# One pipeline by token tile for the scan's finishing, the output projection and the routing

### What is the reference?

```python
# x (1024, 1024); y: the two scan directions summed, per head of 64 channels
y = ys[:, 0] + jnp.flip(ys[:, 1], axis=0)
mean = jnp.mean(y, axis=-1, keepdims=True)
var = jnp.mean(jnp.square(y - mean), axis=-1, keepdims=True)
y = (y - mean) * lax.rsqrt(var + RW_GN_EPS) * ln_g + ln_b
o_rw = (y + bonus).reshape(B, T, C_RW) * g            # g = sigmoid(gd) @ g2
...
o = jnp.concatenate([o_rw, o_da], axis=-1)            # 512 + 512 channels
h = h + o @ w_out
m = rmsnorm(h, norm_ffn_g)
logits = m @ w_router + b_router                      # 32 experts
vals, idx = lax.top_k(logits, 4)
gates = softmax(vals)
h = h + moe(m, ids, gates)
```

### Which lines change?

`finish_rwkv` is gone as a block. Its work is done inside `mix_out_and_route` by token tile (128 tokens by 512 channels) and goes straight into the SBUF tile that the product with `w_out` reads. The affine step moves from VectorE to four ScalarE instructions per tile. The product of a tile is split in two halves of 512 columns, with the turning of the tile before between them. There is one PSUM buffer for the product in place of two. `w_out` is loaded during attention. The places of the last token tile are scattered in the expert block, where two reads of `row_token` are replaced by two small stores to SBUF. The product stays fp32.

```diff
-def finish_rwkv(nc, k, y, bonus, gate_in, g2, ln_g, ln_b, oT, w_out, wo, wo_loaded):
...
+            sp.dma_start(wo[:], w_out.rearrange("(n p) e -> p n e", p=P)).then_inc(wo_loaded, 16)
...
+        rounds = range(-2, NT + 3)
+        A = Steps(" ".join(sum([
+            on(r - 1, "sq root") + on(r + 2, "yroot") + on(r + 1, "aff0 aff1 aff2 aff3")
+            + on(r - 2, "exp") + on(r - 1, "mTa mTb") for r in rounds], [])))
+        V = Steps(" ".join(["expertf", "basef"] + sum([
+            on(r - 1, "h") + on(r + 2, "ysum ymean ymeand ycent ysq yvar") + on(r - 1, "inv m")
+            + on(r - 2, "logit max idx idf neg hot0 hot1 hot2 hot3 mask count inve gate") + on(r + 1, "bon gated")
+            + on(r + 2, "yinv ynorm") + on(r - 3, "rank turned only to place prod dest cast") for r in rounds], [])))
+        M = Steps(" ".join(sum([
+            on(r, "mix0") + on(r - 1, "turn") + on(r, "mix1") + on(r - 2, "rank") + on(r - 1, "logit") + on(r + 2, "ygate yturn")
+            for r in rounds], [])))
...
+            def load_y(t):
                 s = t % DEEP
-                sp.dma_start(ot[s][:], oT_v[:, :, rows(t)]).then_inc(loaded[s], 16)
-                sp.dma_start(xt[s][:], x[rows(t), :]).then_inc(loaded[s], 16)
-            load(0)
+                if t >= DEEP:
+                    sp.wait_ge(pes, M(f"yturn.{t - DEEP}"))
+                sp.dma_start(yf[s][:], y[0][rows(t), :]).then_inc(y_in[s], 16)
+                sp.dma_start(yb[s][:], y[1][rows(t), :]).then_inc(y_in[s], 16)
+            def load_o(t):
+                s = t % DEEP
+                if t >= DEEP:
+                    sp.wait_ge(pes, M(f"mix1.{t - DEEP}"))
+                sp.dma_start(bv[s][:], bonus_v[:, :, rows(t)]).then_inc(o_in[s], 16)
+                sp.dma_start(oc[s][:, RW_TILES:ND, :], oT_v[:, :, rows(t)]).then_inc(o_in[s], 16)
+            def load_x(t):
+                if t >= DEEP:
+                    sp.wait_ge(dves, V(f"h.{t - DEEP}"))
+                sp.dma_start(xt[t % DEEP][:], x[rows(t), :]).then_inc(x_in[t % DEEP], 16)
...
+            for r in rounds:
+                if on_tile(r - 1):
+                    norm(r - 1)
+                if on_tile(r + 2):
+                    y_root(r + 2)
+                if on_tile(r + 1):
+                    affine(r + 1)
+                if on_tile(r - 2):
+                    weigh(r - 2)
+                if on_tile(r - 1):
+                    store(r - 1)
+                if on_tile(r - 1):
+                    copy_turned(r - 1)
...
+            def y_root(t):
+                act.wait_ge(dves, V(f"yvar.{t}"))
+                line(f"yroot.{t}", nc.scalar.activation(yst[t % 2][:, 2, :], yst[t % 2][:, 1, :], ACT.Sqrt,
+                                                        bias=k.eps[:, 2:3], scale=1.0 / HEAD))
+            def affine(t):
+                act.wait_ge(pes, M(f"yturn.{t}"))
+                if t >= DEEP:
+                    act.wait_ge(pes, M(f"mix1.{t - DEEP}"))
+                for c in range(RW_TILES):
+                    line(f"aff{c}.{t}", nc.scalar.activation(
+                        oc[t % DEEP][:, c, :], yp[:, c * P:(c + 1) * P], ACT.Identity, bias=gains[:, 1, c:c + 1],
+                        scale=gains[:, 0, c:c + 1]))
...
+            def center(t):
+                f, b = yf[t % DEEP], yb[t % DEEP]
+                dve.wait_ge(y_in[t % DEEP], t // DEEP * 32 + 32)
+                line(f"ysum.{t}", tt(f[:], f[:], b[:], ALU.add))
+                line(f"ymean.{t}", nc.vector.tensor_reduce(yst[t % 2][:, 0, :], heads(f), AX.X, ALU.add))
+                line(f"ymeand.{t}", nc.vector.tensor_scalar(yst[t % 2][:, 0, :], yst[t % 2][:, 0, :], 1.0 / HEAD, None,
+                                                            ALU.mult))
+                line(f"ycent.{t}", tt(heads(f), heads(f), wide(t, 0), ALU.subtract))
+                line(f"ysq.{t}", tt(b[:], f[:], f[:], ALU.mult))
+                line(f"yvar.{t}", nc.vector.tensor_reduce(yst[t % 2][:, 1, :], heads(b), AX.X, ALU.add))
+            def norm_y(t):
+                f = yf[t % DEEP]
+                dve.wait_ge(acts, A(f"yroot.{t}"))
+                line(f"yinv.{t}", nc.vector.reciprocal(yst[t % 2][:, 2, :], yst[t % 2][:, 2, :]))
+                line(f"ynorm.{t}", tt(heads(f), heads(f), wide(t, 2), ALU.mult))
+            def norm(t):
+                s = t % 2
+                dve.wait_ge(acts, A(f"root.{t}"))
+                line(f"inv.{t}", nc.vector.reciprocal(st[s][:, 0:1], st[s][:, 1:2]))
+                line(f"m.{t}", nc.vector.scalar_tensor_tensor(out=mt[s][:], in0=ht[s][:], scalar=st[s][:, 0:1],
+                                                              in1=gb[:], op0=ALU.mult, op1=ALU.mult))
+            def gate_y(t):
+                s = t % DEEP
+                first = oc[s][:, 0:RW_TILES, :]
+                dve.wait_ge(acts, A(f"aff{RW_TILES - 1}.{t}"))
+                dve.wait_ge(o_in[s], t // DEEP * 32 + 32)
+                line(f"bon.{t}", tt(first, first, bv[s][:], ALU.add))
+                line(f"gated.{t}", tt(first, first, gp[:].rearrange("p (n t) -> p n t", t=P), ALU.mult))
...
+            for r in rounds:
+                if r == 1:
+                    dve.wait_ge(once, 48)
+                if on_tile(r - 1):
+                    add_x(r - 1)
+                if on_tile(r + 2):
+                    center(r + 2)
+                if on_tile(r - 1):
+                    norm(r - 1)
+                if on_tile(r - 2):
+                    choose_experts(r - 2)
+                if on_tile(r + 1):
+                    gate_y(r + 1)
+                if on_tile(r + 2):
+                    norm_y(r + 2)
+                if on_tile(r - 3):
+                    tell_places(r - 3)
...
+            def mix(t, h):
+                s = t % DEEP
+                pe.wait_ge(dves, V(f"gated.{t}"))
+                pe.wait_ge(o_in[s], t // DEEP * 32 + 32)
+                if t:
+                    pe.wait_ge(dves, V(f"h.{t - 1}"))
+                for n in range(ND):
+                    last = nc.tensor.matmul(hp[:, half(h)], oc[s][:, n, :], wo[:, n, half(h)],
+                                            start=(n == 0), stop=(n == ND - 1))
                 last.then_inc(pes, 1)
...
+            def turn_y(t):
+                if t:
+                    pe.wait_ge(dves, V(f"gated.{t - 1}"))
+                for c in range(RW_TILES):
+                    last = nc.tensor.matmul(gp[:, c * P:(c + 1) * P], g2s[:, c * P:(c + 1) * P], gin[:, rows(t)],
+                                            start=True, stop=True)
+                last.then_inc(pes, 1)
+                pe.wait_ge(dves, V(f"ynorm.{t}"))
+                for c in range(RW_TILES):
+                    last = nc.tensor.transpose(yp[:, c * P:(c + 1) * P], yf[t % DEEP][:, c * P:(c + 1) * P], k.ident[:])
+                last.then_inc(pes, 1)
+            pe.wait_ge(early_once, 64)
             pe.wait_ge(wo_loaded, 16)
+            for r in rounds:
+                if r == 1:
+                    pe.wait_ge(once, 48)
+                if on_tile(r):
+                    mix(r, 0)
+                if on_tile(r - 1):
+                    turn(r - 1)
+                if on_tile(r):
+                    mix(r, 1)
+                if on_tile(r - 2):
+                    count(r - 2)
+                if on_tile(r - 1):
+                    logits(r - 1)
+                if on_tile(r + 2):
+                    turn_y(r + 2)
...
+            for q in range(TOP_K):
+                pool.indirect_dma_start(row_token, bass.IndirectOffsetOnAxis(ap=there[:, NT - 1, q:q + 1], axis=0),
+                                        token[:, NT - 1:NT], None).then_inc(scattered, 16)
+            for h in range(2):
+                pool.dma_start(xg[0:1, h * HALF:(h + 1) * HALF], m[0:1, h * HALF:(h + 1) * HALF]).then_inc(tail_stored, 16)
+            pool.wait_ge(tail_stored, 32)
             pool.wait_ge(scattered, 16 * NT * TOP_K)
-            for n in range(2):
-                pool.dma_start(idx[:], row(row_token, 0, P)).then_inc(tail_stored, 16)
-                pool.wait_ge(tail_stored, n * 16 + 16)
...
-            differential_attention(nc, k, zT, da_q_norm_g[0], da_k_norm_g[0], da_lq1[0], da_lk1[0], da_lq2[0],
-                                   da_lk2[0], da_subln_g[0], oT, row_token)
             with nc.sbuf_tensor("wo", [P, ND, D], F32) as wo, nc.semaphore("wo_loaded") as wo_loaded:
-                finish_rwkv(nc, k, y, bonus, gate_in, rw_g2[0], flat(rw_ln_g[0]), flat(rw_ln_b[0]), oT,
-                            w_out[0], wo, wo_loaded)
-                mix_out_and_route(nc, k, x, oT, wo, wo_loaded, norm_ffn_g[0], w_router[0], b_router[0], h1, m,
-                                  chosen, gates, placed, counted, row_token, scattered)
+                differential_attention(nc, k, zT, da_q_norm_g[0], da_k_norm_g[0], da_lq1[0], da_lk1[0], da_lq2[0],
```

(164 more changed lines are left out.)

78 lines of the change are left out of this document (26 added, 52 removed).

### Where does the old version spend its time?

One profiled execution on the slowest core, in us unless ns is written; L12 is line 12 of the kernel. 1 busy time (PEld: TensorE's weight loads), 2 busy tenths in 40 slices (PEclk: granted clock), 3 DMA queues, 4 the chain that ended last, 5 costly groups with the idle time before them and its releaser, 6 DMA issues. The chain is left out here.

```text
span 3706.0 us, 63751 instructions
## 1 busy us (share of the span) xinstructions
PE 3102.3 (84%) x22858; PEld 2137.7 (58%) x22859; DVE 1891.4 (51%) x2668; ACT 1269.7 (34%) x1794; POOL 457.3 (12%) x638
## 2 busy tenths in 40 slices
PE   6999233999999958837738999999998999999977
PEld 4888121888888746623424555555555666666656
DVE  4111686444444437851234655645555656656655
ACT  3111231344343337711213233423333444444421
POOL 3100232121111100000120100111010000000021
PEclk9999655999999969967858999999999999999989
DMA  5331233333333311043126767656767899999973
GB/s 170 102 102 62 77 139 133 101 116 100 101 102 113 129 39 41 7 137 129 57 77 248 258 219 270 236 204 214 273 227 269 303 345 332 336 347 343 326 300 139
DMA packets 399866, 669.28 MB, mean 181 GB/s; under 512 B 44492, under 2 KB 148632, under 8 KB 398744
## 3 DMA queue, kind: packets, MB, share of 16 engines
q1 hardware_dynamic: 345912, 530.22, 41.0%
q0 software_dynamic: 30032, 68.48, 5.6%
q10 hardware_dynamic: 23856, 69.74, 5.2%
HBM read 549.01 MB, written 119.30 MB: 180 GB/s over the span
## 5 line engine op out<-in xcount | busy, mean ns | idle before, releaser
L1962 DVE TENSOR_TENSOR wrest<-wslot,whigh 128x2048 fp32r<-128x2048 f32 x264 | 586.8, 2285 | 10.7 <-ACT whigh L1879 10.0
L1879 ACT CAST whigh<-wslot 128x2048 fp32r<-128x2048 f32 x264 | 483.8, 1900 | 1.4 <-issue 1.4
L2173 PE MATMUL hc<-wslot,aTt 128*128 128x512 f32 x1024 | 455.9, 598 | 0.0
L2173 PEld LDWEIGHTS hc<-wslot,aTt 128*128 128x128 f32 x1024 | 186.8, 190 | 233.1 <-issue 212.6
L2121 PE MATMUL hc<-whigh,xparts 128*128 128x512 f32 x544 | 220.3, 405 | 0.0
L2123 PE MATMUL hc<-whigh,xparts 128*128 128x512 f32 x544 | 212.9, 391 | 0.0
L2122 PE MATMUL hc<-wrest,xparts 128*128 128x512 f32 x544 | 212.8, 391 | 0.0
L663 ACT COPY N<-pb 128x256 f32<-128x256 f32 x288 | 107.3, 373 | 275.8 <-PE pb L793 256.2
L2129 PE MATMUL hc<-whigh,xparts 128*128 128x512 f32 x480 | 194.1, 404 | 0.0
L1883 ACT ACTIVATE sig<-glu 128x512 f32<-128x512 f32 (+1 forms) x80 | 50.6, 632 | 411.9 <-DVE glu L1974 340.9
L2130 PE MATMUL hc<-whigh,xparts 128*128 128x512 f32 x480 | 187.5, 391 | 0.0
(11 more groups left out here) (399 smaller groups left out, 5963.1 us busy)
## 6 DMA issues: line engine op xcount, KB each, us to landing
wslot<-in_w SPq DMA_DIRECT2D x192, 2048.0 KB
expert_out<-zeros ACTq DMA_DIRECT2D x15, 2048.0 KB, 7.6
scan_ops<-res SPq DMA_DIRECT2D x8, 2048.0 KB, 8.1
opt<-scan_ops SPq DMA_DIRECT2D x64, 256.0 KB, 3.2
expert_out<-yo ACTq DMA_DIRECT2D x64, 256.0 KB, 7.3
win<-in_w_in SPq DMA_DIRECT2D x27, 512.0 KB, 4.1
zT<-z POOLq DMA_DIRECT2D x27, 512.0 KB, 3.0
byhead<-scan_ops SPq DMA_DIRECT2D x128, 64.0 KB, 2.9
```

Of the source, the lines that this page charges most:

```text
L1879: nc.scalar.copy(part_of(w_high[c], h), part_of(w[c], h)).then_inc(high_made, 1)
L1962: nc.vector.tensor_tensor(part_of(w_rest[c], h), part_of(w[c], h), part_of(w_high[c], h), ALU.subtract).then_inc(rest_made, 1)
L2173: return nc.tensor.matmul(hc[c][:], aT[:, q, :], w[c][:, q, :], start=False, stop=(q == ND - 1))
```

### How fast was the old version?

| | |
|---|---|
| time, median of 3 runs | 3713.54 us (3708.17 to 3715.39) |
| the profiled execution's own time | 3707.52 us |
| its span | 3706.0 us |
| granted TensorE clock, mean | 0.909 |
| TensorE busy | 3102.3 us (84%) |
| VectorE busy | 1891.4 us (51%) |
| ScalarE busy | 1269.7 us (34%) |
| GpSimd busy | 457.3 us (12%) |
| DMA, mean | 181 GB/s |

### What was predicted before the run?

The prediction took no engine to be full where the change acts, the blocks waiting on one another; 66 + 34 + 6 + 6 = 112 us saved gave 3601 us, 8 times in 10 between 3583 and 3628.

### What happened to the run time?

Run time went down by 2.8%.

| | before | after |
|---|---|---|
| time, median | 3712.57 us (4 runs, 3708.17 to 3715.39) | 3608.95 us (4 runs, 3605.88 to 3613.52) |
| profiled execution's own time | 3707.52 us | 3605.88 us |
| its span | 3706.0 us | 3604.4 us |
| TensorE clock granted, mean | 0.909 | 0.920 |

The ratio is 0.9723, 95% interval 0.9706 to 0.9740: 103.6 us less. The timeline after answers to the earlier trace rows; the residual add shown is the last of eight.

A forecast was written before the change was run, and what follows sets the result against it.

The forecast's parts named there:

- Head: First load of the finishing block to first product with w_out: needs one finished token tile, starts about 19 us in, 66 us saved.
- Rounds: First product to last residual add: halved product covers the 6.7 us wait; seven rounds of 20.5 us, 34 us saved.
- Tail: Last residual add to last cast of places: last tile turned without waiting for the previous tile's places, 6 us saved.
- Change of block: Last cast of places to expert plan: last scatter leaves the block end, about 6 of 15.6 us saved.
- The experts behind should keep their time: Expert stage behind the expert plan: its time was to stay the same, with no term in the sum.
- Slower by chained waits: Rival for the rounds: product, add, norm, gate and next product in line, some 36 us a round, 3731 us; slower 0.03.

### Why the prediction held: two errors of 20 us that cancelled

The forecast was 3601 us (3583 to 3628), measured were 3608.95. The main cause of the outcome is the merged pipeline: the stretch from the finishing's first load to the expert plan fell from 321.8 to 195.6 us, 126 us less, and the stretch behind the plan gave 20 us of that back. The total came out 8 us from the forecast because two misses of 20 us had opposite signs; that is luck.

- **Head, 66 us forecast, 64.3 measured: right in the idea and in the sum, but both terms of the sum were off.** The product no longer waits for the whole of the scan's output to be finished, stored and loaded again, and it starts 21.1 us after the first load, not 85.4. The forecast let VectorE begin after 10.6 us, as before, and gave two tiles of work some 9 us. VectorE began after 3.8 us, and the work took 17.3; that these two errors cancelled is luck too. With w_out loaded at the block's start instead of during attention it started after 31.1 us and the kernel took 3617.43 us: of the head's gain the early load is worth 10 us, and by subtraction merging has the rest. The load itself landed before the product was ready; it took some 4.2 of the 6.2 MB that were moved in the first 18 us, and the first tile's loads landed late. A load of w_out further behind in the block was not tried.
- **Rounds, forecast 20.5 us each and 34 us in all, measured 17.6 us and 53.8 us: the wait went as forecast, but not mainly by the split, and the length of a round was mis-sized.** The forecast said that the product in halves covers the wait of 6.7 us for the turned copy. The wait is gone (TensorE is busy 139.75 of 140 us), but with the turning put behind the whole product only 0.9 us of it came back, and a round took 20.0 us, not the 27.2 of before. The rows put the rest down to ScalarE: before, it took the new tile's squares and root and issued its stores ahead of the turned copy, so the copy began 5.4 us after the turning; in the changed program these come earlier, and with the turning behind the whole product the copy began as soon as the turning ended. The size was off because the forecast priced each piece by the rows of before, where TensorE had just waited: 3.6 us for the logits and 14.6 to 16.3 us for a product. The logits ran at a granted clock of 0.50 there and at 1.00 after, in 1.95 us; the two halves of the product take 14.06 us. The gap cost its own length and the clock of what came behind it. The split alone is worth 18 us: with the turning put behind the whole product the kernel took 3627.02 us, from a wait of 0.9 us a round and slower pieces behind it, at a mean granted clock of 0.92. The Trainium skill, "TensorE: Matmul & The Clock Gate", section "What's actually happening", says that TensorE's clock is held at 1.2 GHz or let through at 2.4 GHz by how busy the engine has been. The trace agrees: the logits have 0.50 behind the wait and 1.00 in the gapless rounds.
- **Tail, 6 us forecast, 6.5 measured: right.** The last tile is turned without waiting for the places of the one before: 5.7 us after its residual add, not 15.5.
- **Change of block, 6 us forecast, 1.5 measured: wrong, nothing was saved that stands clear of the spread.** From the last cast of places to the expert plan six profiles of the changed kernel and its variants have 14.1 to 16.1 us, and two of the kernel before, as it was and with its late tiles shifted, 15.6 and 14.0. The last tile's scatters left the block, but behind those of the tile before GpSimd stands idle 10.3 us until the next block begins, as it did for 9.8 us before. What that wait holds was not tried.
- **"The experts behind should keep their time": wrong, by 20.3 us.** Two tensors that now stay allocated moved the tiles that hold the experts' weights by 160 bytes against `xparts`, the tile of tokens that TensorE multiplies them with. An fp32r product is issued every 234 ns instead of 227, and an expert takes 40.81 us instead of 40.26. Three runs show it: the kernel before with nothing but a shift of 160 bytes took 3728.18 us, 19 us more; the changed kernel with a shift of 512 bytes took 3588.41 us; and with `xparts` moved along by 160 bytes, 3588.89 us. A shift of 192 bytes stayed at 3607.13 us. Without the shift the change is thus worth some 119 us, ratio 0.968, beside 3707.36 us of the kernel before timed with it.
- **Slower by chained waits, 36 us a round: did not come about.** VectorE has 81 us of work in 140 us, so its line of waits hardly held a product up: of TensorE's idle time before the products 0.2 us ends with the residual add.
- The remaining -4.3 us, the later start of the finishing, need not be the change's: in the seven other profiled executions, of the kernel after and the six variants, the block began at 1601.7 to 1605.0 us, and among these are the kernel before with a shift of its late tiles (1603.3 us) and the one without the early load of w_out (1602.1 us).
- The move of the affine step to ScalarE and the single PSUM buffer for the product were not tried by themselves.

The Trainium skill, "TensorE: Matmul & The Clock Gate", section "Step-by-step: what each phase is for", states that the streaming operand and the weight loads have independent read ports in SBUF and that a weight load takes no read bandwidth from the running product. If nothing tied the two operands together, the distance of their addresses would not matter. For fp32r it did: it moved the interval of the products by 7 ns, and the measurement decides. Whether these 7 ns arise at the read ports, no run here shows.

### What carries over to other kernels?

Price a piece of TensorE work that a change will put behind busy work by rows at that clock, not by rows that follow a wait: here 1.95 us instead of 3.62. Before a wait is put down to the order of the engine that waits, look at what the engine that ends it does first: 5.4 of the 6.7 us lay in ScalarE's order. When a change adds a tensor that stays allocated, check which later tiles move against a tile at a fixed place; 160 bytes cost 20 us in products that the diff never touched, and moving the fixed tile along gave them back. Merge blocks by the tile that the next product needs, and keep large loads out of the first microseconds of the merged block.

### What did the runs show of the hardware?

- fp32r products of 128x128 by 128x512, each with its own weight load, were issued every 227 ns (mean record 391 to 392 ns) when the streamed tiles stood 0 or 512 bytes further against the source of the weight loads than in the kernel before, and every 234 ns (398 ns) at 160 bytes further; at 192 bytes further the mean record was 398 ns as well. That the streamed tile itself started 160 bytes off made no difference once the source moved along. Which distances between are fast, and what in SBUF or TensorE makes it so, stays open.
- The fp32 products of the same stage (598 ns), ScalarE's and VectorE's splits (1900 and 2284 ns) did not change with any of these shifts.
- In a round in which TensorE idled 0.9 us and then went on with small products, the granted clock fell from 1.00 to 0.50 while these ran, and the round had a mean of 0.92; with no wait, and the turning between the halves of the product, the mean was 0.99. The small products stood in another order too, so how much of the fall is the wait's is not separated.
- A load of 4 MB issued together with 256 and 512 KB loads delayed these: one of 512 KB took 9.8 us to land instead of 4.7.
